# Row scales broadcast by DMA, final sums by a matmul with ones, and unread matmuls in the first gaps

### What is the reference?

```python
def rmsnorm(x, g):
    xf = x.astype(jnp.float32)
    y = xf * lax.rsqrt(jnp.mean(xf * xf, axis=-1, keepdims=True) + EPS)
    return (y * g.astype(jnp.float32)).astype(x.dtype)

    h = rmsnorm(x, g_mix[i])
    z = h @ w_in[i]                       # (B, S, 3072), split into q, k, v, g, u, sv
    ...
    r = chunk_retention(q, k, v)          # rotary q and k, decayed, chunk of 64
    r = layernorm_nogain(r).reshape(B, S, RET_WIDTH) * ret_norm_g[i]
    y_ret = jax.nn.silu(g) * r
    y_sg = spatial_gating(jax.nn.gelu(u), jax.nn.gelu(sv), w_s[i], b_s[i], sg_norm_g[i])
    x = x + jnp.concatenate([y_ret, y_sg], axis=-1) @ w_out[i]
    hf = rmsnorm(x, g_ffn[i]) @ w_ff1[i]
    x = x + jnp.square(jax.nn.relu(hf)) @ w_ff2[i]
    gate = jax.nn.sigmoid(rmsnorm(x, g_ple[i]) @ w_ple_gate[i])
    x = x + gate * (p[i] @ w_ple[i])
return rmsnorm(x, g_final)
```

### What was edited?

It has three parts. (1) For tiles 2 to 15, apart from the last two norms of tile 15 (54 norms), the transposing and broadcasting matmuls are left out: the scale is written to a row in HBM and read back by a DMA that broadcasts it to 128 partitions. For the norms 1 to 3 the sums' columns are taken with a stride of four tokens, so that the row comes back in order; for norm 0 it comes back permuted and `m_u` reads it with a stride. (2) In the last tile the final norm's sums are made on all partitions by matmuls with a 128x128 matrix of ones, and the scale by a square root on ScalarE and a reciprocal on VectorE, after both halves of the gate. (3) In the schedule's first 135 us, matmuls of ones are put into TensorE's scheduled gaps, into PSUM banks that nobody reads until they are overwritten.

```diff
--- before.py
+++ after.py
@@ -254,6 +254,44 @@
 
 
 
+def keep_warm(order, reads, mm):
+    out, used, seen = [], set(), set()
+    fresh = []
+    for op in order:
+        if op.eng != "pe":
+            continue
+        for b, s in op.writes:
+            if b.pool == "psum" and id(b) not in seen:
+                seen.add(id(b))
+                fresh.append((op, b, s))
+    first = {id(op): (b, s) for op, b, s in reversed(fresh)}
+    end, nxt = 2.0, 0
+    for op in order:
+        if op.eng == "pe" and op.start < 135.0:
+            gap = op.start - end
+            early = op.start < 30.0
+            n = int(gap * (1.1 if early else 0.75) / MM)
+            if gap > 0.8 and n > 0:
+                tgt = first.get(id(op))
+                if tgt is None:
+                    later = [(b, s) for o, b, s in fresh if o.start >= op.start and b.slot not in used]
+                    tgt = later[0] if later else None
+                if tgt is not None:
+                    b, s = tgt
+                    w = Op()
+                    w.eng, w.dma, w.nbytes = "pe", None, 0
+                    w.fn = mm(b, n)
+                    w.reads, w.writes, w.bufs, w.vt = reads, [(b, s)], [b], op.vt
+                    w.start, w.end, w.deps = end, op.start, []
+                    out.append(w)
+            end = max(end, op.end)
+        for b in op.bufs:
+            if b.pool == "psum":
+                used.add(b.slot)
+        out.append(op)
+    return out
+
+
 class Tracker:
     ENGS = ("pe", "act", "dve", "pool", "sp")
 
@@ -449,6 +487,8 @@
     out_d = nc.dram_tensor("out", [NT, 128, 8, TT], F32, kind="ExternalOutput").ap()
     wb_d = nc.dram_tensor("wb", [len(UNITS), 128, 4096], BF16, kind="Internal").ap()
 
+    rs_d = nc.dram_tensor("rsd", [4 * NT, TT], F32, kind="Internal").ap()
+
     g = Graph()
     for name, n in KN_NSLOT.items():
         g.pool(name, n, ordered=name not in ("psum", "TG", "st", "rsB"))
@@ -475,7 +515,7 @@
         T["rel"] = sb("rel", [128, N["rel"], 512], F32)
         T["rsB"] = sb("rsB", [128, N["rsB"], 512], F32)
         T["scr"] = sb("scr", [128, N["scr"], 512], F32)
-        T["st"] = sb("st", [128, N["st"], 40], F32)
+        T["st"] = sb("st", [128, N["st"], 34], F32)
         T["hl"] = sb("hl", [128, N["hl"], 128], BF16)
         T["rT"] = sb("rT", [128, N["rT"], 128], BF16)
         T["Sbf"] = sb("Sbf", [128, N["Sbf"], 512], BF16)
@@ -483,7 +523,8 @@
         Sst = sb("Sst", [128, 512], F32)
         ident = sb("ident", [128, 128], BF16)
         sel = sb("sel", [128, 512], BF16)
-        ones = sb("ones", [128, 1], BF16)
+        ones = sb("ones", [128, 128], BF16)
+        epsc = sb("epsc", [128, 1], F32)
         cs = sb("cs_s", [128, C_W], F32)
         bB = sb("bB_s", [128, 512], F32)
         wsTb = sb("wsTb", [128, 512], BF16)
@@ -543,6 +584,7 @@
               [(sI, 1)], [c("sel")], V0)
         g.add({"pool": (0.3, lambda e: e.memset(NEGH[:, :], -0.5))}, [], [const("NEGH")], V0)
         g.add({"pool": (0.3, lambda e: e.memset(ones[:, :], 1.0))}, [], [const("ones")], V0)
+        g.add({"pool": (0.3, lambda e: e.memset(epsc[:, :], EPS))}, [], [const("epsc")], V0)
         g.add({"dve": (TINY, lambda e: e.tensor_scalar(out=csc(C_RET, 4), in0=csc(C_RET, 4), scalar1=0.5 * 128.0 ** 0.5, scalar2=None,
                                                       op0=ALU.mult))}, [c("cs")], [const("reth")], V0 + 1)
         cload("DTm", DTm[:, :], DTm_d[:, :], 14.0, 262144)
@@ -706,6 +748,7 @@
             nb = W // 128
             xreg = (lambda j: [(X[t][j], 0), (X[t][j], 1)]) if half is None else (lambda j: [(X[t][j], "h%d" % half)])
             p, st = g.buf("psum"), g.buf("st")
+            by_dma = t > 1 and half is None and not (t == NT - 1 and which > 1)
             acc = None
             for j in range(4):
                 s = g.buf("sq")
@@ -717,7 +760,7 @@
                         r = None
                         for k in range(2):
                             for b in range(nb):
-                                r = e.matmul(ps(p)[:, b:b + 1], ap(a)[:, k, b * 128:(b + 1) * 128], ones[:, :],
+                                r = e.matmul(ps(p)[:, b:b + 1], ap(a)[:, k, b * 128:(b + 1) * 128], ones[:, 0:1],
                                              start=(j == 0 and k == 0 and b == 0), stop=(j == 3 and k == 1 and b == nb - 1))
                         return r
                     g.add({"pe": (0.055 * 2 * nb, psums)}, [(s, 0), c("ones")], [(p, 0)], vt)
@@ -735,7 +778,10 @@
                 def sums(e, a=acc):
                     r = None
                     for b in range(nb):
-                        r = e.matmul(ps(p)[:, b:b + 1], ap(a)[:, 0, b * 128:(b + 1) * 128], ones[:, :], start=True, stop=True)
+                        col = ap(a)[:, 0, b * 128:(b + 1) * 128]
+                        if by_dma and which:
+                            col = ap(a)[:, 0, :].rearrange("p (n b) -> p b n", b=NB)[:, b, :]
+                        r = e.matmul(ps(p)[:, b:b + 1], col, ones[:, 0:1], start=True, stop=True)
                     return r
                 g.add({"pe": (0.065 * nb, sums)}, [(acc, 0), c("ones")], [(p, 0)], vt)
             g.add({"dve": (TINY, lambda e: e.tensor_scalar(out=stc(st, 0, nb), in0=ps(p)[:, 0:nb], scalar1=1.0 / D,
@@ -755,6 +801,14 @@
                 g.add({"dve": (TINY, lambda e: e.tensor_scalar(out=stc(st, 12, 4), in0=stc(st, 4, 4), scalar1=0.5,
                                                               scalar2=None, op0=ALU.mult))},
                       [(st, "rs")], [(st, "rh")], vt)
+            if by_dma:
+                rb, dr, row = g.buf("rsB"), g.buf(None), rs_d[4 * t + which]
+                g.add({"sp": (0.1, lambda e: e.dma_start(out=row.rearrange("(p b) -> p b", b=4), in_=stc(st, 4, 4)))},
+                      [(st, "rs")], [(dr, 0)], vt, dma=lambda: ("rw", st.slot), nbytes=2048, lat=4.0)
+                g.add({"sp": (0.1, lambda e: e.dma_start(
+                    out=ap(rb), in_=row.rearrange("(o n) -> o n", o=1).partition_broadcast(128).rearrange("a o n -> a (o n)")))},
+                    [(dr, 0)], [(rb, 0)], vt, dma=lambda: ("rb", rb.slot), nbytes=262144, lat=4.0)
+                return st, rb
             hl, rT = g.buf("hl"), g.buf("rT")
             if t < 2 and which == 0:
                 vt = 45.0 + t
@@ -787,6 +841,32 @@
             g.add({"act": (t_act(W), lambda e: e.activation(out=ap(rb)[:, 0:W], in_=ps(p)[:, 0:W], func=AF.Copy))},
                   [(p, 0), (p, 1)], [(rb, 0)], vt)
             return st, rb
+
+        def sum_last(t, vt, c0, W, reg):
+            p = g.buf("psum")
+            for j in range(4):
+                s = g.buf("sq")
+                g.add({"act": (t_act(2 * W), lambda e, s=s, j=j: e.activation(
+                    out=ap(s)[:, :, 0:W], in_=ap(X[t][j])[:, :, c0:c0 + W], func=AF.Square))},
+                      [(X[t][j], reg)], [(s, 0)], vt)
+
+                def bsum(e, s=s, j=j):
+                    r = None
+                    for k in range(2):
+                        r = e.matmul(ps(p)[:, 0:W], ones[:, :], ap(s)[:, k, 0:W], start=(j == 0 and k == 0),
+                                     stop=(j == 3 and k == 1))
+                    return r
+                g.add({"pe": (2 * W * MM / 512, bsum)}, [(s, 0), c("ones")], [(p, 0)], vt)
+            return p
+
+        def rstd_last(p, vt, W, after, ta):
+            rb = g.buf("rsB")
+            g.add({"act": (t_act(W) + ta, lambda e: e.activation(out=ap(rb)[:, 0:W], in_=ps(p)[:, 0:W], func=AF.Sqrt,
+                                                                scale=1.0 / D, bias=epsc[:, :]))},
+                  [(p, 0), c("epsc")] + after, [(rb, 0)], vt)
+            g.add({"dve": (0.17 + W / 960.0, lambda e: e.reciprocal(out=ap(rb)[:, 0:W], in_=ap(rb)[:, 0:W]))},
+                  [(rb, 0)], [(rb, 0)], vt, lock=("dve",))
+            return rb
 
         def cast(t, vt, on_dve=False):
             dst = g.buf("TG")
@@ -1053,7 +1133,13 @@
                 g.add(mmgroup(lambda p=p: ps(p), lambda kc, ks=ks: ap(u)[:, kc, ks],
                               lambda kc: ap(n1)[:, kc, :], 8), UB(u) + m.A1, [(p, 0)], vt.v)
                 ug = g.buf("scr")
-                g.add({"dve": (T512, lambda e, p=p, ug=ug: e.tensor_tensor(out=ap(ug), in0=ps(p), in1=ap(m.rb), op=ALU.mult))},
+                if m.t > 1:
+                    fu = lambda e, p=p, ug=ug: e.tensor_tensor(
+                        out=ap(ug).rearrange("q (b p) -> q b p", b=4), in0=ps(p).rearrange("q (b p) -> q b p", b=4),
+                        in1=ap(m.rb).rearrange("q (p b) -> q b p", b=4), op=ALU.mult)
+                else:
+                    fu = lambda e, p=p, ug=ug: e.tensor_tensor(out=ap(ug), in0=ps(p), in1=ap(m.rb), op=ALU.mult)
+                g.add({"dve": (T512, fu)},
                       [(p, 0), (m.rb, 0)], [(ug, 0)], vt.v)
```

(43 more changed lines are left out.)

### What did one profiled run look like?

How to read it: one execution, slowest core, us unless ns; L and a number is a source line. 1 busy time by engine, 2 the same in 40 slices (tenths; PEclk the granted TensorE clock), 3 DMA queues, 4 the chain that set the end, 5 groups by cost and what they waited for, 6 DMA issues and landing times.

```text
span 3102.4 us, 46572 instructions; the slowest of 8 cores (3093.1 to 3102.4 us)
## 1 busy us (share of the span) xinstructions
PE 3030.4 (98%) x15385; PEld 1439.7 (46%) x15689; DVE 1874.8 (60%) x3334; ACT 1191.5 (38%) x2052; POOL 686.6 (22%) x616
## 2 busy tenths in 40 slices
PE   6899999999999999999999999999999999999997
PEld 2444444444444444444444444444444444444444
DVE  6855657656566564665756656565565656656454
ACT  6643354433333434334334333333334333333322
POOL 4622122212031220313113031120312203121011
PEclk9999999999999999999999999999999999999999
DMA  9966676646657465474645657456474654745442
GB/s 249 295 215 209 192 224 197 211 148 169 207 150 217 142 186 199 142 216 159 196 161 169 211 150 217 150 166 214 151 210 146 177 195 154 218 141 185 161 166 81
DMA packets 160435, 569.73 MB, mean 184 GB/s; under 512 B 73916, under 2 KB 76092, under 8 KB 110024
## 3 DMA queue, kind: packets, MB, share of 16 engines
q1 hardware_dynamic: 160200, 566.73, 58.4%
HBM read 490.65 MB, written 60.82 MB: 178 GB/s over the span
## 4 chain that ended last, share of the span: by engine, by line
PE 93%; DMA 3%; DVE 1%; issue 1%; SPq 1%; POOL 0%; ACT 0%; DVEq 0%; ACTq 0%; POOLq 0%
PE ps L677 90%; DMA xb<-wf 2%; SPq L519 1%; PE ps L783 0%; PE ps L1215 0%; PE ps L1066 0%; PE ps L907 0%; PE ps L937 0%; PE ps L939 0%; PE ps L949 0%; DMA xb<-pT 0%; DMA out<-xb 0%; PE ps L738 0%; DVE scr L862 0%; POOL hT L1042 0%
## 5 line engine op out<-in xcount | busy, mean ns | idle before, releaser
L677 PE MATMUL ps<-TG,ring 128*128 128x512 bf16 x7444 | 1687.3, 380 | 14.1 <-DVE scr L862 2.2
L677 PEld LDWEIGHTS ps<-TG,ring 128*128 128x128 bf16 x7616 | 739.1, 98 | 876.9 <-issue 13.9
L677 PE MATMUL ps<-hT,ring 128*128 128x512 bf16 x3982 | 914.1, 379 | 5.3
L677 PEld LDWEIGHTS ps<-hT,ring 128*128 128x128 bf16 x4096 | 393.1, 98 | 451.9
L1097 DVE SCALAR_TENSOR_TENSOR rel<-ps,rsB 128x512 f32<-128x512 f32 x512 | 351.8, 690 | 318.7 <-PE ps L677 293.9
L1100 ACT ACTIVATE hT<-rel 128x512 bf16<-128x512 f32 x437 | 274.5, 629 | 675.6 <-DVE rel L1097 591.2
L677 PE MATMUL ps<-ring,TG 128*128 128x512 bf16 x1520 | 362.3, 381 | 5.8 <-DVE scr L862 3.3
L712 ACT ACTIVATE sq<-xb 128x1024 bf16<-128x1024 f32 (+1 forms) x260 | 269.4, 1037 | 168.9 <-POOL xb L1174 42.8
L1116 DVE TENSOR_TENSOR xb<-xb,ps 128x512 f32<-128x512 f32 x288 | 196.3, 683 | 191.3 <-PE ps L677 162.5
L1101 POOL TENSOR_TENSOR hT<-rel 128x512 bf16<-128x512 f32 x75 | 77.9, 1039 | 915.1 <-DVE rel L1097 902.1
L677 PEld LDWEIGHTS ps<-ring,TG 128*128 128x128 bf16 x1536 | 149.2, 98 | 180.5 <-issue 9.1
(11 more groups left out here) (131 smaller groups left out, 2201.0 us busy)
## 6 DMA issues: line engine op xcount, KB each, us to landing
ring<-wb SPq DMA_DIRECT2D x366, 1024.0 KB, 5.5
xb<-wf SPq DMA_DIRECT2D x100, 512.0 KB, 8.6
xb<-xT SPq DMA_DIRECT2D x64, 512.0 KB, 10.0
out<-xb SPq DMA_DIRECT2D x60, 512.0 KB, 9.5
wb<-ring SPq DMA_DIRECT2D x26, 1024.0 KB, 9.6
xb<-ROT SPq DMA_DIRECT2D x16, 512.0 KB, 10.1
xb<-pT SPq DMA_DIRECT2D x16, 512.0 KB, 10.3
TG<-wf SPq DMA_DIRECT2D x4, 512.0 KB, 14.9
```

Source lines behind the costliest of these rows:

```text
L677: r = e.matmul(out(), lhs(k), rhs(k), start=(start + k == 0), stop=(start + k == total - 1))
```

### What were the times without the change?

| what | before |
|---|---|
| measured time, median of 3 | 3102.5 us (3099.65 to 3252.79) |
| time of the profiled execution | 3104.02 us |
| span of its slowest core | 3102.4 us |
| TensorE (PE) busy | 3030.4 us, 98% |
| VectorE (DVE) busy | 1874.8 us, 60% |
| ScalarE (ACT) busy | 1191.5 us, 38% |
| GpSimd (POOL) busy | 686.6 us, 22% |
| chain that ended last, by engine | PE 93%, DMA 3%, DVE 1% |
| DMA packets, MB | 160435, 569.73 |

### What happened to the run time?

Change in run time: -0.29%.

The changed kernel took 3093.03 us (median of 10 runs, the fastest 3089.55) where the kernel before took 3102.43 us: a ratio of 0.9971, with a 95% interval of 0.996 to 0.9982. That is 9.4 us less, of which the interval is sure of 5.6 to 12.4 us. The profiled execution took 3089.55 us. It was the shortest of its kernel, so the two profiled executions differ by more (14.5 us) than the medians. The medians count all ten executions, of which three of each kernel took over 100 us longer with one half of the chip at a lower clock; the ratio and its interval leave those out, and the other seven have medians of 3101.7 and 3091.71 us, 10.0 us apart.

The account below looks back on a forecast made before the run. The prediction took TensorE, busy 2684.79 of 2700 us from 200 to 2900 us, as the limit. It summed 3102.5 - 14.6 (matmuls) + 3 (DMAs) - 3 (end) - 3 (fillers) = 3085 us, range 3068 to 3103 us.

Parts of the forecast that it names:

- The removed slots: Steady stretch, 54 norms: one transposing and four broadcasting matmuls taken from TensorE's full stream, 0.27 us each norm, 14.6 us gained.
- The DMAs' price: Steady stretch: two dependent DMAs per scale in the in-order queue that also issues the weights, about 3 us given back.
- its fear: In most of 54 norms, late scales or held-up weights cost TensorE 0.6 us each, ending at 3115 us; no separate chance.
- The end: Behind the last matmul: one square root and one reciprocal replace split, transpose and broadcast, 3 us gained.
- The fillers: First 135 us: raising TensorE's lowered clock helps only the matmuls behind the last weights, 3 us gained.
- the weights as the limit: At 30 to 40 and 120 to 140 us, DMA was busy 0.99 and 0.95 with weights, limiting the gain.
- fillers that run into real work: Case for the first 135 us: the fillers then gain none of their 3 us; no chance given.

### Why was the prediction right in its main term and wrong in two others?

The forecast was 3085 us, from 3102.5 - 14.6 for the removed matmuls + 3 for the DMAs - 3 for the end - 3 for the fillers. The kernel took 3093.03 us, in the range of 3068 to 3103 us and a gain of 9.4 us instead of 17.5. The 8 us that are missing are two terms: the end, which lost 1.65 us where 3 us had been booked as gain, and the fillers, which gave nothing for their 3 us. The main cause of the gain is the one named: TensorE's stream was full in the steady stretch, and one transposing and four broadcasting matmuls were taken out of it in 54 norms.

**The removed slots: right, in mechanism and size.** The forecast took the cost from start to start (0.05 + 0.22 us) and not from the matmuls' own durations. With five unread 128-column matmuls put behind the sums of each norm, and the DMAs kept, the stretch between the first and the last scaling of the hidden layer grew from 2843.05 to 2858.45 us: 15.4 us, where 54 x 0.27 = 14.6 us had been forecast. With the scales by matmul again, and all else as changed, the stretch was 2854.95 us, as in the kernel before (2854.75), and the kernel took 3102.74 us, no gain at all. On the cores on which TensorE had no wait the product is met exactly: 2840.6 us after the change and 2855.7 us with the unread matmuls, 15.1 us or 54 x 0.28.

**The DMAs' price: the size was right by luck, the way was not.** The forecast set the removed slots against two dependent DMAs in the queue that also brings the weights, and gave back 3 us; its fear was that TensorE would wait for late scales or weights. Measured is 2858.45 - 2854.95 = 3.5 us, the same matmul slots with and without the DMAs. But on none of the eight cores was a wait of TensorE ended by a scale that came by DMA, or by weights, though write and read of a scale took 5.4 and 7.2 us to land. Part of the price is the matmuls for the sums: with their columns taken in strides of four tokens, they hold the stream for 0.13 us instead of 0.10 (1017.42 to 1017.55 us after, 1022.98 to 1023.08 us before), and for the 40 norms that take them so that is 40 x 0.03 = 1.2 us. On cores without any wait, the DMA path lengthened the stretch by 1.0 to 1.1 us (2855.7 against 2854.6 to 2854.7 us, both with the matmul slots filled), which fits this part alone.

The rest goes with waits. The largest is for a sum of squares at 457 us, 2.6 us on the core that was slowest, behind which the matmuls ran slower (two rows of TensorE, then two stretches whose granted clock is the third number from the end):

```profile
457.59 0.24 PE L784 MATMUL ps<-ones,sq 128*128 128x1 bf16 x4 [2.56 <-DVE sq L774]
457.69 2.43 PE L719 MATMUL ps<-TG,ring 128*128 128x512 bf16 x8
...
458.00:460.00 2.00, 2.00 (x9) 0.77 (x7) 1.97 (x6) 0.98 (x1) 0.54 (x1) 0.72 0.76 260
460.00:462.00 2.00, 2.00 (x6) 0.65 (x5) 1.29 (x6) 1.27 (x2) 0.94 (x1) 0.50 0.72 297
```

TensorE had waited 2.56 us, and then its granted clock was 0.72 and 0.50, the lower level of 1.2 GHz. That cost another 2 x 0.28 + 2 x 0.50 = 1.6 us of full speed, so the wait and the clock together make 4.1 of the 5.9 us by which this core's stretch (2846.5 us) is above the shortest. On three more cores TensorE waited 1.07 to 2.16 us for the same sum, and eight matmuls behind it took 1.89 us as elsewhere: there the clock did not fall. Two cores had no wait at all before the last tile's gate, and theirs are the shortest stretches, 2840.6 us each.

The norm that was waited for is one of the first two tiles', whose scales still come by matmuls, so it is not a late scale either. On the slowest core ScalarE, which makes the squares, had itself waited for DMAs not long before: 3.0 us for a float32 weight until 447.35 us, and 2.2 us for a part of x until 452.77 us. The same wait of TensorE stands on one of eight cores in the kernel with the scales by matmul, on six of eight with the unread matmuls, and on none before the change. So it comes mostly with the DMA path, but the new order alone can bring it; which transfer delays it was not tried.

**The end: wrong in sign.** The forecast gained 3 us there, because a square root and a reciprocal replace the split of the scale, its transpose and its broadcast. From the last scaling of the hidden layer to the end, a core took 66.85 us instead of 65.2, 1.65 us more. The step that failed is that one square root and one reciprocal were counted as a short chain: a reciprocal takes 1.75 us for 128x256, and there are two, in a row on VectorE with all sixteen final scalings, which now come behind both halves of the gate. The table that ScalarE loads for the square root (1.28 us) was not counted either; VectorE sat idle for 0.82 us before its row, and without the load the root would have been ready when VectorE was. With the scales by matmul and the new final norm kept, the end took 66.0 us. But that kernel and the changed one agree to 0.01 us up to the end of the last scaling on VectorE (62.04 and 62.03 us behind the hidden layer's last, on core 0, where it was 60.84 us before). So the new norm itself lost 1.2 us, and the rest lies behind the last scaling: from its end to the end of the span it is 4.3 us before the change, 4.0 us with the scales by matmul and 4.8 us after it. What fills that time the profile doesn't show. With the two reciprocals left out of the changed kernel, the end took 63.1 us, 2.1 us less than before the change, so the forecast's sign and two thirds of its size would have been right without them. Of VectorE the Trainium skill says, in "VectorE: DVE Perf Modes", section "First, the fixed hardware budget", that a reciprocal is an iterative division with a repeat count of 8 in the pipe. The trace agrees in direction: 1.75 us for 128x256 against 3.26 / 8 = 0.41 us for a scaling of the same size.

**The fillers: nothing for the 3 us forecast.** They did what they are made to do: the granted clock from 30 to 40 us was 1.00 instead of 0.66, and the mean over all cores 0.997 instead of 0.995. But without them the kernel took 3091.99 us, and with them 3093.03 us, at ratios of 0.9972 and 0.9971. The DMA share of that stretch was 0.98 without them and 1.01 with them, which fits that the arrival of the weights sets the time there and a faster matmul only waits longer for the next ones; no run took the weights' arrival away to show it, and none tells whether the fillers gave something and took it back by standing before real matmuls. The forecast named both (the weights as the limit, and fillers that run into real work) and still booked 3 us for the matmuls behind the last weights; that was not there.

The terms as measured, in medians of the cores, are -11.7 us in the steady stretch (-15.4 for the slots and +3.5 for the DMA path, which sum to -11.9 against the kernel with the scales by matmul) and +1.65 us at the end: about -10 us, against 9.4 us less for the kernel.

### What carries over to other kernels?

In a stream that is full, price a small matmul by the distance from its start to the next one's start, multiply by the count, and trust the product; to prove it, put unread ones back. At a kernel's end there is no other work to hide behind: add up each engine's row with measured durations, and look up the operation that is new to the kernel, because the schedule's assumption for it (0.44 us for 1.75) is not evidence. A higher granted clock is no gain by itself: ask first whether TensorE or a DMA sets the time in that stretch. And where a stage has eight cores, compare the cores without a wait with each other: they separate what a change costs in slots from what it costs in waits.

### What did the runs show of the hardware that was not expected?

- A VectorE product of 128x512 with one float32 operand read from SBUF with a stride of 16 bytes took 1073 ns, against 679 ns with a plain one. "SBUF — State Buffer" of the Trainium skill, section "Door 1: The DMA port swizzle", says that SBUF has lines of 16 bytes and that each access that crosses to a new line pays a penalty; this trace agrees, with one element for each line at 1.58 times the time.
- A TensorE weight load from bfloat16 columns with a stride of four tokens took longer too: over strided and plain ones together, the median load for the sums went from 96 to 113 ns, the longest from 98 to 126 ns.
- A 2 KB write to HBM took 5.4 us to land in the median, and a read of the row to 128 partitions 7.2 us, beside transfers of 1 MB in the same queue.
- Behind a wait of 2.56 us in a full stream TensorE's granted clock was 0.50 for 2 us, behind waits of 1.07, 1.38 and 2.16 us on other cores the matmuls kept their pace.
